# A hybrid decoder block on eight cores: TensorE multiplies ones before the first weights arrive, and the early steps of every engine are reordered

**Profile.** How to read it: one execution, slowest core, us unless ns; L and a number is a source line. 1 busy time by engine, 2 the same in 40 slices (tenths; PEclk the granted TensorE clock), 3 DMA queues, 4 the chain that set the end, 5 groups by cost and what they waited for, 6 DMA issues and landing times.

```text
span 655.8 us, 6514 instructions; the slowest of 8 cores (647.9 to 655.8 us)
## 1 busy us (share of the span) xinstructions
PE 515.8 (79%) x2054; PEld 261.5 (40%) x2054; DVE 451.3 (69%) x1175; ACT 164.3 (25%) x379; POOL 169.6 (26%) x179
## 2 busy tenths in 40 slices
PE   3999999999999898868758757748639649659765
PEld 1464586464454378623323223223213214224222
DVE  4968989798889965296593584593594494394444
ACT  4865742001142012222121120120120121021112
POOL 0025100003300013344425225325225325224300
PEclk9999999999999999987879889879778789788898
DMA  8995378354997949999999999999999999999992
GB/s 236 321 315 192 129 254 265 105 196 147 318 337 274 268 165 323 319 339 336 346 343 333 330 341 331 343 341 332 341 340 335 342 335 341 340 331 341 345 336 98
DMA packets 34594, 191.90 MB, mean 293 GB/s; under 512 B 3968, under 2 KB 4224, under 8 KB 17280
## 3 DMA queue, kind: packets, MB, share of 16 engines
q0 software_dynamic: 18432, 134.23, 60.3%
q1 hardware_dynamic: 15696, 56.66, 26.3%
q10 hardware_dynamic: 432, 0.61, 0.3%
HBM read 190.95 MB, written 0.52 MB: 292 GB/s over the span
## 4 chain that ended last, share of the span: by engine, by line
PE 41%; DMA 24%; DVE 20%; issue 11%; ACT 3%; POOL 1%; SPq 0%; POOLq 0%; DVEq 0%; ACTq 0%
DMA rows<-in_experts,idx 22%; PE main L962 10%; PE main L919 8%; PE main L920 8%; PE main L921 8%; PE main L1163 4%; DVE junk L1650 3%; DVE wf L1283 2%; DMA x_turned<-in_x_turned 1%; DVE match L1636 1%; DVE match L1637 1%; DVE chosen L1638 1%; POOL rows L699 1%; PE misc L943 1%; PE misc L1179 1%
## 5 line engine op out<-in xcount | busy, mean ns | idle before, releaser
L962 PE MATMUL main<-rows,diag 128*128 128x512 f32 x508 | 264.6, 684 | 110.3 <-ACT diag L726 110.3
L1650 DVE CUSTOM_DVE_ANT_0 junk<-rows,x_expert 128x1024 f32<-128x1024 f32 x128 | 154.0, 1224 | 124.9 <-DMA rows<-in_experts,idx 124.6
L962 PEld LDWEIGHTS main<-rows,diag 128*128 128x128 f32 x508 | 110.0, 221 | 265.0 <-issue 134.2
L699 POOL DMA_INDIRECT rows<-in_experts,idx x128 | 139.1, 1087 | 247.9 <-PE main L962 202.3
L919 PE MATMUL main<-w,x_turned 128*128 128x512 bf16 (+1 forms) x192 | 68.3, 356 | 12.6 <-DVE w L1279 9.9
L920 PE MATMUL main<-w,x_turned 128*128 128x512 bf16 (+1 forms) x192 | 68.3, 356 | 0.0
L921 PE MATMUL main<-w,x_turned 128*128 128x512 bf16 (+1 forms) x192 | 68.1, 355 | 0.0
L893 ACT ACTIVATE gel<-hid 128x4 f32<-128x4 f32 (+2 forms) x37 | 7.6, 205 | 237.6 <-DVE hid L1650 237.6
L1283 DVE TENSOR_TENSOR wf<-wf 128x1024 bf16<-128x1024 f32 x44 | 56.7, 1370 | 0.3
L726 ACT ACTIVATE diag<-con,fac 128x128 f32<-128x128 f32 x127 | 41.1, 391 | 8.3 <-DVE fac L1237 7.8
L643 POOL TENSOR_SCALAR stat<-stat 128x1 f32<-128x1 f32 (+2 forms) x11 | 5.3, 482 | 126.8 <-ACT x_rows L745 55.6
(11 more groups left out here) (363 smaller groups left out, 594.0 us busy)
## 6 DMA issues: line engine op xcount, KB each, us to landing
wf<-in_weights SPq DMA_DIRECT2D x44, 512.0 KB, 7.7
wf<-in_weights SPq DMA_DIRECT2D x4, 2048.0 KB, 9.6
stage<-in_weights SPq DMA_DIRECT2D x20, 256.0 KB, 9.7
x_turned<-in_x_turned SPq DMA_DIRECT2D x8, 512.0 KB, 8.2
x_rows<-in_x_rows SPq DMA_DIRECT2D x8, 512.0 KB, 10.1
more_stage<-in_weights SPq DMA_DIRECT2D x12, 256.0 KB, 9.4
apart<-in_weights SPq DMA_DIRECT2D x4, 512.0 KB, 6.4
rows<-in_experts,idx POOLq DMA_INDIRECT x128, 21.2
```

Of the source, the lines that this page charges most:

```text
L699: pool.indirect_dma_start(buf[n % NBUF][:, :], None, ins["experts"], bass.IndirectOffsetOnAxis(idx[:, n:n + 1], 0)).then_inc(got[n % NBUF] ...
L962: mm = pe.matmul(sum_ps[j][:, :], diag[:, n % 8, :], buf[n % NBUF][:, D + j * HALF:D + (j + 1) * HALF], start=False, stop=n == LAST - 1)
L1650: dve.tensor_tensor_reduce(junk[:, n % 2, :], buf[n % NBUF][:, 0:D], xe[:, :], 1.0, 0.0, ALU.mult, ALU.add, hid[:, n:n + 1]).then_inc(dott ...
```

**Timings so far.**

- time: 654.54 us median of 3 (654.39 to 655.48)
- profiled execution: 657.89 us; span of its slowest core 655.8 us (cores 647.9 to 655.8)
- PE, DVE, ACT, POOL busy: 79%, 69%, 25%, 26% of the span
- chain that ended last: PE 41%, DMA 24%, DVE 20%, issue 11%, ACT 3%
- of it rows<-in_experts,idx: 22%
- DVE busy, 70 to 100, 100 to 130, 130 to 160 us: 27.50, 27.46, 26.97 us of 30 each
- PE busy, same stretches: 29.57, 30.00, 28.56 us
- DVE and PE busy, 190 to 220 us: 27.61 and 28.05 us of 30

**Task.**

```python
n = rms_norm(x); z = n @ w_in                      # q, k, v, g, u, q_m, gates
ret = retention(rope(q), rope(k), v)               # chunks of 128 tokens, state carried over chunks
ret = rms(ret) * silu(g)
ssm = s5(u)                                        # complex diagonal SSM, gelu, GLU
mattn = attention(q_m, rms_norm(mem) @ w_mem_kv)   # 256 memory tokens
merged = sig(gate_r)*(ret @ w_ret) + sig(gate_s)*(ssm @ w_s5) + sig(gate_m)*(mattn @ w_mem)
h = x + merged @ w_out
# PEER: 8 heads, top 16 of 128x128 product keys; each token gathers 128 expert rows
s = keys . (rms_norm(h) @ w_q);  s_top, i_top = top_k(s, 16)
s_fin, sel = top_k(s_top[0][:, None] + s_top[1][None, :], 16);  idx = 128*i_0 + i_1
hid = x_h @ u_exp[idx];  out = (gelu(hid) * softmax(s_fin)) @ v_exp[idx]
y = rms_norm(h + out)
```

**Modification.** TensorE multiplies a tile of ones 26 times into the bank of the state (which the state's first real matmul starts anew) before its first real matmul. Block 0 of x comes in two halves with a split each; block 1 comes behind pieces 1 and 2 of k, and TensorE takes the first three pieces of k for block 0 before block 1. VectorE splits x 3 and does k 2 ahead of the S5 tables. The gain of the own block (own) and several conversions (low) change places. ScalarE makes the high halves of amix and rturn, which VectorE made. The third row of each PEER head is found from the top three of each half, ahead of the full sort, so that GpSimd's gathers wait at n = 0, 1, 2, 3, 8 of each head.

```diff
 PE_STEPS
-    ("pair", "k"), ("pair", "v"), ("pair", "u"), ("state", 0), ("v", 2), ("state", 1), ("u", 2), ("k", 2), ("bturn",), ("k", 3),
-    ("v", 3), ("memrow",), ("v", 4), ... ("u", 4), ("lturn", 0), ("lturn", 1), ("state", 4),
-    ("lturn", 2), ("lturn", 3), ("v", 5), ("u", 5), ("v", 6), ("u", 6), ...
+    ("pair", "k"), ("pair", "v"), ("pair", "u"), ("state", 0), ("v", 2), ("state", 1), ("u", 2), ("k", 2), ("k", 3), ("bturn",),
+    ("v", 3), ("v", 4), ("memrow",), ... ("u", 4), ("v", 5), ("state", 4), ("u", 5),
+    ("lturn", 0), ("lturn", 1), ("v", 6), ("lturn", 2), ("lturn", 3), ("u", 6), ...
-    ("y",), ("gate", 5), ("br", 0, 2), ("glu",), ("br", 0, 1), ("br", 0, 0), ("br", 1, 2), ("br", 1, 1), ("gturn", 0), ("br", 1, 0), ...
+    ("y",), ("gate", 5), ("glu",), ("br", 0, 2), ("br", 0, 1), ("br", 0, 0), ("br", 1, 2), ("gturn", 0), ("br", 1, 1), ("br", 1, 0), ...
 DVE_STEPS
-    ("x", 0), *split("k", 0, 1), ("x", 1), *split("k", 1, 8), ("rope", 0), ...
-    *split("uq", 0, 8), ("x", 2), ("rope", 1), ("s5", 0), ("s5", 1), ("x", 3), ("memlo",), ("memdiag",), ("k", 2), ("x", 4),
-    *split("mem", 0, 3), ("s5", 2), ("k", 3), *split("mem", 3, 5), ("own",), *split("mem", 5, 8), ("bturn",), ("memrow",), ("s5", 3),
-    ("x", 5), ("own_low",), ("s5", 4), ("k", 4), ("mk",), ...
+    ("first", 0), *split("k", 0, 1), ("first", 1), *split("k", 1, 3), ("x", 1), *split("k", 3, 8), ("rope", 0), ...
+    *split("uq", 0, 8), ("x", 2), ("rope", 1), ("s5", 0), ("x", 3), ("s5", 1), ("k", 2), ("x", 4), ("memlo",), ("memdiag",),
+    *split("mem", 0, 3), ("k", 3), *split("mem", 3, 8), ("bturn",), ("memrow",), ("s5", 2), ("k", 4), ("x", 5), ("mk",), ("own",), ("s5", 3),
+    ("own_low",), ("s5", 4), ...
-    ("score",), *low(("gate", 4), 0, 1), ("anorm",), *low(("gate", 4), 1, 4), ("g", 7), *low(("gate", 5), 0, 1), ("mix",), ("amix",), ("retained",), *low(("gate", 5), 1, 4),
-    ("rturn",), ("y",), *low(("br", 0), 0, 4), *low(("br", 1), 0, 3), ("glu",), ...
+    *low(("gate", 4), 0, 3), ("q", 7), ... ("score",), *low(("gate", 4), 3, 4), ("anorm",), *low(("gate", 5), 0, 3), ("g", 7), *low(("gate", 5), 3, 4), *low(("br", 0), 0, 1), ("mix",), ("amix",),
+    ("retained",), *low(("br", 0), 1, 3), ("rturn",), ("y",), *low(("br", 0), 3, 4), *low(("br", 1), 0, 3), ("glu",), ...
 SP_STEPS
-    ("tokens", 0), *split("k", 0, 1), ("tokens", 1), *split("k", 1, 8), ...
+    ("first", 0), *split("k", 0, 1), ("first", 1), *split("k", 1, 3), ("tokens", 1), *split("k", 3, 8), ...
 GpSimd, at its start
+        pool.memset(warm[:, :, :], 1.0)
         pool.memset(ones[:, :], 1.0)
         pool.memset(one(MINUS_HALF), -0.5).then_inc(half_set, 1)
 TensorE, at its start
+        pe.wait_ge(half_set, 1)
+        for _ in range(WARMING):        # 26
+            pe.matmul(state_ps[:, :], warm[:, 0, :], warm[:, :, :].rearrange("p a b -> p (a b)"), start=True, stop=True)
         pe.wait_ge(con_in, 16)
 the pair
-                for kd in range(KD):
+                order = [(kd, b) for kd in range(KD) for b in range(2)]
+                if s[1] == "k":
+                    order = [(kd, b) for b in range(2) for kd in range(3)] + order[6:]
+                for kd, b in order:
                     rows_ready(pe, unit, kd)
...
+                    if s[1] == "k" and (kd, b) in ((0, 0), (4, 0), (0, 1)):
+                        pe.wait_ge(x_split, {(0, 0): 1, (4, 0): 2, (0, 1): 3}[kd, b])
 ScalarE
+            elif k == "amix":
+                by_pe(act, s)
+                act.activation(mo_hl[:, :, 0, :], bank(s)[:, 0:SW].rearrange("p (a t) -> p a t", a=2), ACT.Copy).then_inc(mo_hi, 1)
+            elif k == "rturn":
+                by_pe(act, s)
+                act.activation(ret_hl[:, :, 0, :], bank(s).rearrange("p (h t) -> p h t", h=RH), ACT.Copy).then_inc(ret_hi, 1)
 VectorE
+            if k == "first":
+                rows = slice(KD // 2 * s[1], KD // 2 * (s[1] + 1))
+                dve.wait_ge((first_in, xf_in[0])[s[1]], 16)
+                tt(xh[0][:, rows, :, 0], xf[0][:, rows, :], xh[0][:, rows, :, 1], ALU.subtract).then_inc(x_split, 1)
...
-                link(dve.tensor_copy(ret_hl[:, :, 0, :], src))
+                dve.wait_ge(ret_hi, 1)
                 out_done(s, tt(ret_hl[:, :, 1, :], src, ret_hl[:, :, 0, :], ALU.subtract))
...
-                link(tt(step, codes[:, 0:1], codes[:, 1:2], ALU.subtract))
-                link(stt(chosen[:, 1:2], step, above, codes[:, 1:2], ALU.mult, ALU.add))
-                dve.tensor_copy(idx[:, PK * hd + 1:PK * hd + 2], chosen[:, 1:2]).then_inc(idx_ready, 1)
+                link(tt(steps, row_code, col_code, ALU.subtract))
+                stt(idx[:, PK * hd + 1:PK * hd + 2], step, first_row, col_code[:, 1:2], ALU.mult, ALU.add).then_inc(idx_ready, 1)
+                link(tt(steps, steps, row_wins, ALU.mult))
+                link(tt(steps, steps, col_code, ALU.add))
+                link(tt(step, steps[:, 1:2], steps[:, 0:1], ALU.subtract))
+                stt(idx[:, PK * hd + 2:PK * hd + 3], step, first_row, steps[:, 0:1], ALU.mult, ALU.add).then_inc(idx_ready, 1)
```

More of the change, by code:

```diff
@@ L143 @@
 PE_STEPS = [
[4 rows of a table removed]
-    ("gate", 1), ("q", 7), ("bu", 1), ("gate", 2), ("gate", 3), ("qkturn", 1), ("qkturn", 0), ("ascore", 0), ("ascore", 1), ("score",), ("g", 7),
-    ("aturn", 0), ("aturn", 1), ("mix",), ("amix",), ("gate", 4), ("rturn",), ("y",), ("gate", 5), ("br", 0, 2), ("glu",), ("br", 0, 1),
-    ("br", 0, 0), ("br", 1, 2), ("br", 1, 1), ("gturn", 0), ("br", 1, 0), ("out_half", 0), ("gturn", 1), ("out_half", 1), ("out", 0), ("out", 1), ("hturn", 0), ("hturn", 1), ("wq", 0), ("score2", 0), ("wq", 1), ("score2", 1), ("wq", 2),
[4 rows of a table added]
+    ("gate", 1), ("q", 7), ("bu", 1), ("gate", 2), ("qkturn", 1), ("qkturn", 0), ("gate", 3), ("ascore", 0), ("ascore", 1), ("score",), ("g", 7),
+    ("aturn", 0), ("aturn", 1), ("mix",), ("amix",), ("gate", 4), ("rturn",), ("y",), ("gate", 5), ("glu",), ("br", 0, 2), ("br", 0, 1),
+    ("br", 0, 0), ("br", 1, 2), ("gturn", 0), ("br", 1, 1), ("br", 1, 0), ("out_half", 0), ("gturn", 1), ("out_half", 1), ("out", 0), ("out", 1), ("hturn", 0), ("hturn", 1), ("wq", 0), ("score2", 0), ("wq", 1), ("score2", 1), ("wq", 2),
     ("score2", 2), ("wq", 3), ("score2", 3), ("sel", 0), ("xe",), ("wq", 4), ("score2", 4), ("wq", 5), ("score2", 5), ("wq", 6), ("score2", 6),
@@ L155 @@
 DVE_STEPS = [
-    ("x", 0), *split("k", 0, 1), ("x", 1), *split("k", 1, 8), ("rope", 0), *split("v", 0, 5), ("k", 0), *split("v", 5, 8), ("k", 1),
-    *split("uq", 0, 8), ("x", 2), ("rope", 1), ("s5", 0), ("s5", 1), ("x", 3), ("memlo",), ("memdiag",), ("k", 2), ("x", 4),
-    *split("mem", 0, 3), ("s5", 2), ("k", 3), *split("mem", 3, 5), ("own",), *split("mem", 5, 8), ("bturn",), ("memrow",), ("s5", 3),
-    ("x", 5), ("own_low",), ("s5", 4), ("k", 4), ("mk",), *low(("gate", 0), 0, 4), ("mtab", 0), ("mtab", 1), ("x", 6), ("mtab", 2),
+    ("first", 0), *split("k", 0, 1), ("first", 1), *split("k", 1, 3), ("x", 1), *split("k", 3, 8), ("rope", 0), *split("v", 0, 5), ("k", 0), *split("v", 5, 8), ("k", 1),
@@ L160 @@
+    *split("uq", 0, 8), ("x", 2), ("rope", 1), ("s5", 0), ("x", 3), ("s5", 1), ("k", 2), ("x", 4), ("memlo",), ("memdiag",),
+    *split("mem", 0, 3), ("k", 3), *split("mem", 3, 8), ("bturn",), ("memrow",), ("s5", 2), ("k", 4), ("x", 5), ("mk",), ("own",), ("s5", 3),
+    ("own_low",), ("s5", 4), *low(("gate", 0), 0, 4), ("mtab", 0), ("mtab", 1), ("x", 6), ("mtab", 2),
     *low(("gate", 1), 0, 4), ("x", 7), ("cs", 7), *low(("gate", 2), 0, 4), ("k", 5), *low(("gate", 3), 0, 4), ("k", 6), ("uturn",),
@@ L165 @@
-    ("br", 0, 0), *low(("out", 0), 0, 1), ("br", 1, 2), ("br", 1, 1), ("gturn", 0), *low(("out", 0), 1, 2), ("br", 1, 0),
-    *low(("out", 1), 0, 1), ("gturn", 1), *low(("out", 1), 1, 2), *low(("out", 0), 2, 4), *low(("out", 1), 2, 4), ("out", 0), ("out", 1), ("hturn", 0),
+    ("carry",), *low("g", 0, 3), ("scan", 0), *low("g", 3, 4), *low(("gate", 4), 0, 3), ("q", 7), ("scan", 1), ("unturn", 1), ("ascore", 0), ("ascore", 1),
+    ("score",), *low(("gate", 4), 3, 4), ("anorm",), *low(("gate", 5), 0, 3), ("g", 7), *low(("gate", 5), 3, 4), *low(("br", 0), 0, 1), ("mix",), ("amix",),
@@ L167 @@
+    ("retained",), *low(("br", 0), 1, 3), ("rturn",), ("y",), *low(("br", 0), 3, 4), *low(("br", 1), 0, 3), ("glu",), ("br", 0, 2), *low(("br", 1), 3, 4),
+    ("br", 0, 1), *low(("out", 0), 0, 1), ("br", 0, 0), *low(("out", 0), 1, 2), ("br", 1, 2), ("gturn", 0), ("br", 1, 1), *low(("out", 1), 0, 1), ("br", 1, 0),
+    *low(("out", 1), 1, 2), ("gturn", 1), *low(("out", 0), 2, 4), *low(("out", 1), 2, 4), ("out", 0), ("out", 1), ("hturn", 0),
     ("hturn", 1), ("sel", 0), ("xe",),
@@ L173 @@
     *split("mem", 0, 3), ("rows", 7), ("rows", 4), ("v", 3), *split("mem", 3, 8), ("rows", 5), ("s5", 3), ("rows", 6), ("s5", 4), ("own",),
-    ("v", 4), ("mv",), ("u", 3), ("u", 4), ("lturn", 0), ("lturn", 1), ("lturn", 2), ("lturn", 3), ("v", 5), ("u", 5), ("v", 6), ("u", 6),
```

(62 more changed lines are left out.)

3 lines of the change are left out of this document (removed), and 6 rows, old and new, of the table PE_STEPS.

**After the run.** Run time went up by 0.73%.

| | before | after |
|---|---|---|
| time, median | 654.82 us (6 runs) | 660.09 us (6 runs) |
| ratio to before | | 1.0073, 95% interval 1.0053 to 1.0094 |
| profiled execution | 657.89 us | 659.20 us |
| span of its slowest core, us | 655.8 | 657.4 |
| spans, mean of the cores, us | 651.1 | 655.5 |

The kernel became slower by 0.73%, 4.8 us by the ratio, where 5.5 us less was forecast. One of the six runs after (683.9 us) had two cores of one die at a lower clock, and the ratio leaves it out. The single profiled execution of before lay 3 us above its median, so times are compared by the ratio, and places in the trace by their means over the eight cores.

A forecast was written before the change was run, and what follows sets the result against it. It took TensorE to set the pace up to the first gathers and DMA from about 240 us on; 2.9 + 1.0 + 1.0 + 1.0 = 5.9 us, taken as 5.5, gave 649.0 us, range 646.3 to 652.0.

The forecast's parts named there:

- TensorE sets the pace up to the gathers: Up to the first expert gathers: TensorE sets the pace, waiting less than 20 us in all between 10 and 240 us.
- 0.4 us off: Whole sum: 5.9 us taken as 5.5, since VectorE, 90% busy from 70 to 160 us, cannot follow everywhere.
- VectorE's moves in the middle cost nothing: VectorE's middle: no loss in the sum; its supply of v and uq, 0.75 us a piece, tight but should hold.
- strongest way to the other side: Middle: VectorE sets the pace, front's gain becomes waits, extra operations delay head 0 by 0.7 us; 655.2 us, no separate chance.
- the front's 3.9 us: Front of the kernel: the gain that the strongest way to the other side would turn into waits for conversions.
- slower 0.03: Whole kernel: chance 0.03 of slower, against 0.90 for faster by over 0.2% and 0.07 for within 0.2%.
- 14 slow matmuls cost 2.9 us, which the ones save: Pair of k, 12.52 to 18.46 us: 14 matmuls at 0.42 us would take 0.22 us each, saving 2.9 us.
- the gap before block 1's split: Front: block 1's split comes about 1.5 us later, block 0's nine matmuls fill the gap; nothing counted.
- x 3 ahead of the S5 table: 1.0 us: TensorE's waits for split x: the second, of 1.0 us, is removed by the earlier x 3; 1.0 us.
- Copies to ScalarE and conversions in gaps: 1.0 us: Around the branches: ScalarE takes copies of 0.58 and 0.43 us from VectorE, conversions move into gaps; about 1.0 us.
- The third row early: 1.0 us: Start of the expert gathers: the third row needs no full sort, filling about 1 us of idle DMA; 1.0 us.
- the first theory: Follow-up forecast: TensorE's stall at u 3 costs the time; reading v 4 first gives 648 to 651 us.

**Why the prediction was wrong.**

The kernel took 0.73% longer (ratio 1.0073, 1.0053 to 1.0094), where 5.5 us less was forecast. The main cause, shown by three runs: the change put k 4 (VectorE's turning of the keys of block 4) ahead of own (the gain of the core's own block) and S5 step 3 (small tables) in VectorE's list. k 4 writes the buffer that TensorE's state 2 reads, and state 2 starts at 83.9 us. VectorE gets there at some 79 us and stands 5.0 to 6.0 us, by core, and the 5.7 us of own and S5 step 3, which need nothing from TensorE, come after that instead of in it. x 6, the split of block 6 that TensorE needs for its next blocks, comes 5.7 us later than before, and the first gather goes out 5.8 us later. With only own and S5 step 3 moved back ahead of k 4 the ratio fell from 1.0073 to 0.9985 and the first gather came at 237.8 us, as before (237.7), though on a chip on which the kernel before takes 0.7% longer (each ratio is against the kernel before on the same chip). With VectorE's order from S5 step 2 to k 4 as before it fell to 0.9942. With only k 4 moved ahead of own and S5 step 3 in the kernel before, that kernel took 1.94% longer and VectorE waited 8.5 us at k 4.

The waits of VectorE account for the places. The front alone (the ones, x in halves and the new order of k's pieces), put into the kernel before, has x 6 at 101.6 us, 7.5 us before the changed kernel's 109.1. Of these, 5.7 us are the wait at k 4 and 1.3 us a longer wait for ScalarE's high half of own (2.9 us instead of 1.6). From x 6 to the first gather VectorE's time outside its waits is 117.8 to 118.4 us in all eight kernels profiled.

Step by step:

- *TensorE sets the pace up to the gathers.* This step failed, and it decides the sign. TensorE was busy 29.57 of 30 us from 70 to 100 us and VectorE 27.50, and the prediction read the first as the limit and, though it had VectorE 90% busy, took only 0.4 us off for it. The two were almost equally tight. The 2.5 us that VectorE had free can't cover a wait of 6 us. A busy share tells how much work an engine has, and the new order changed where it must wait.
- *VectorE's moves in the middle cost nothing.* This step failed too: the sum had no term at all for them, though the diff shows k 4 moving ahead of own and S5 step 3, and they cost 1.3% (ratio 1.0073 with them, 0.9942 without), some 8.6 us. The check that was missed is one of two times: the new list brings VectorE to k 4 at some 80 us, and state 2, which must be over first, begins at 89.8 us in the trace before (core 1). The wait is to be read off before the change is built. The prediction did name VectorE as its strongest way to the other side, but only as a loss of the front's 3.9 us, with 655.2 us as its time, and gave slower 0.03. What came was another mechanism, an added wait.
- *14 slow matmuls cost 2.9 us, which the ones save.* This term was too large. 14 x 0.20 us is 2.8 us. On the slowest core of the profile before, the first matmuls of k did go at 0.42 us each, the 1.2 GHz pace, although the granted clock reads 1.00, and in the changed kernel they go at 0.22 us from the start; but the term was taken from one core. In the traces before, 8 to 16 of the 512-column matmuls ran slow by core, and the state's first matmul started at 36.7 to 40.8 us; with the whole front it started at 35.5 to 38.5 us, 2.0 us earlier on the mean. The page "TensorE: Matmul & The Clock Gate" of the Trainium skill (Part 1, What's actually happening) says that the same kernel has 6, 11 or 14 slow matmuls by the phase at its start; these cores vary in the same way. And the gap before block 1's split, which block 0's nine matmuls were to fill, is still there: TensorE waits for that split on six of the eight cores, 0.5 to 1.9 us, where before six waited 0.6 to 1.7 us. Without the ones but with the rest of the front, the state's first matmul started at 37.4 us against 37.1 us with them, so most of the gain seems to come from x in halves and from the new order of pieces, for which the prediction counted nothing. The front alone, in the kernel before, is worth 2.1 us (ratio 0.9968, 0.9949 to 0.9987) and reaches the end.
- *x 3 ahead of the S5 table: 1.0 us.* It held: the wait of 1.0 us for the split of x 3 is gone. The way from the state's first matmul to state 2 fell by more, from 49.0 to 47.0 us: a wait of 0.4 us before S5's B is turned (bturn) went too, and the other 0.6 us isn't traced. So it is luck that the forecast 3.9 us for the front and x 3 agree with the 4.0 us by which the kernel was ahead at state 2: 2.0 and 2.0 us where 2.9 and 1.0 were forecast. Nor is that lead worth its size at the end: with VectorE's middle put back it was 1.0 us at state 2, and that kernel was the fastest.
- *Copies to ScalarE and conversions in gaps: 1.0 us.* This didn't come. From the split of x 6 to the first gather it takes 134.3 us, and 134.2 before. VectorE's time outside its waits there is 118.3 us after and 117.8 before, and it now waits 0.6 us for ScalarE's copy of ret_hl, which is as long as the copy that it gave away (0.58 us on the chain). With VectorE's middle put back the stretch takes 131.8 us, again with 118.3 us outside the waits: what fell is the wait for TensorE's projections of k, from 8.5 us before to 4.4. The new orders of TensorE and ScalarE may be behind that; no run isolates them.
- *The third row early: 1.0 us.* It goes out 4.7 us sooner after the first. From the first gather to the end of the span the mean over the cores is 412.0 us, 413.5 before; but three more kernels with the early third row, on the chip of the first runs, have 412.6, 413.4 and 413.9 us, and the front alone, with none of this, has 412.3. Not shown either way.

Why TensorE's own longest wait misled the first theory: it stands 11.3 us before u 3 (block 3's projection through u), on every core, because u 3 needs the bank of v 4 and ScalarE reads v 4 only behind S5 step 4. With v 4 read first that wait was gone and the time stayed (ratio 1.0070, 1.0049 to 1.0090): TensorE then stood about 9 us at x 6. Both waits are fed by the same late VectorE. The page "PSUM — Partial Sum Buffer" of the Trainium skill (Engine vs sequencer instructions) says that the queues of ScalarE, VectorE and GpSimd are strictly first in, first out; the traces agree, as no step of VectorE starts between the table of k 4 (to 79.8 us) and kdec at 85.43 us, though own and S5 step 3 wait for nothing.

One cure was not tried. State 2 waits for nothing but its place in TensorE's list: what it reads was ready at 56.9 us (v 2 to 47.9, kdec of block 2 to 56.9 us, core 4), and TensorE does 10.7 us of matmuls of the memory (mv and mk, 73.59 to 84.28 us) ahead of it. With state 2 ahead of these it would be over before VectorE needs the buffer at 79.8 us; that is an estimate from these rows.

**What to carry to other kernels.**

When a step moves forward in an engine's list, compare the time at which the engine will reach it with the time at which what it needs is there. If the second is later, everything behind it can pay the difference, whatever the busy share says; put work that waits for nothing in between, or bring what it needs forward. Where an engine stands long, ask who feeds the releaser before pricing the wait: here the removal of an 11.3 us wait brought the first gather 1.1 us forward and left the time where it was, since the next wait had the same source. And a cost that depends on when the chip's state flips, as the slow first matmuls do, is to be read on all cores, not on the slowest one.

**What the runs showed of the hardware.**

TensorE's wait costs more than its length. In the changed kernel it did nothing from 86.2 to 97.5 us, and then 20 matmuls of 256 columns followed each other every 0.21 us instead of 0.11 until 101.7 us, the 1.2 GHz level, which is 2 us more of TensorE's time on top of the wait; the windows of the trace (core 4; length, busy time and count of each engine, then granted clock, DMA share, GB/s) show the lower clock:

```profile
75.00:87.00 12.00, 11.22 (x101) 9.81 (x99) 6.23 (x9) 7.96 (x13) 1.44 (x3) 1.00 0.07 29
87.00:98.00 11.00, 0.51 (x3) 0.42 (x4) 7.46 (x28) 4.41 (x10) 0.62 (x2) 0.70 0.78 238
98.00:103.00 5.00, 5.00 (x32) 3.69 (x31) 4.97 (x5) 0.59 (x2) 0.00 (x0) 0.64 0.02 5
```

With v 4 read first the wait of 8.8 us for x 6 ended the same way, with five 512-column matmuls 0.43 us apart. Matmuls of ones at the start don't keep the pace through an idle time behind them: with the ones, four of the forty cores profiled still did a run of real matmuls at the slow pace. With the front alone in the kernel before, TensorE of one core stood 1.14 us behind the ones and 1.01 us three matmuls later, and its next eight matmuls went 0.42 us apart, at a granted clock of 0.68 from 10 to 15 us. In the kernel before, the granted clock reads 1.00 from 12.5 to 18.5 us while the matmuls go at the 1.2 GHz pace, so at the start the spacing of the matmuls is the better witness.

Two chips differed by 0.7% on the same kernel: 654.85 and 659.18 us for the kernel before.
